# Throwaway products in TensorE's pauses, ranks from three matmuls, and a first expert round without a branch

**Profiler page.** The page is one execution under the profiler, slowest core; times in us unless marked ns, Lnnn a source line. Parts: engine busy times, 40 slices in busy tenths (PEclk is TensorE's granted clock), DMA queues, the critical chain, the costliest instruction groups (busy, mean ns, idle before and its releaser), DMA issues.

```text
span 2311.8 us, 29933 instructions
## 1 busy us (share of the span) xinstructions
PE 2145.8 (93%) x10992; PEld 1754.6 (76%) x10993; DVE 786.7 (34%) x1526; ACT 714.7 (31%) x1144; POOL 549.2 (24%) x257
## 2 busy tenths in 40 slices
PE   5999899998999999879998999988999999999857
PEld 3766467876888887657664678768999999999845
DVE  6553631255220224573546312551101111111144
ACT  4433444333651332543334433331000000000034
POOL 1322123433443443223221234411000000000012
PEclk8999999999999999989999999988999999999979
DMA  4311112332332332213211133226899999989722
GB/s 106 83 46 48 42 42 71 97 91 82 91 105 86 93 108 90 64 48 82 55 44 37 46 82 95 87 92 178 235 262 250 247 239 245 264 234 246 201 75 72
DMA packets 513135, 275.03 MB, mean 119 GB/s; under 512 B 22294, under 2 KB 505110, under 8 KB 513058
## 3 DMA queue, kind: packets, MB, share of 16 engines
q1 hardware_dynamic: 508770, 259.30, 41.6%
q0 software_dynamic: 4288, 14.71, 2.0%
HBM read 264.51 MB, written 9.44 MB: 119 GB/s over the span
## 4 chain that ended last, share of the span: by engine, by line
PE 81%; DVE 7%; issue 5%; ACT 4%; DMA 1%; POOL 1%; DVEq 0%; ACTq 0%; POOLq 0%; SPq 0%
PE ps L1185 25%; PE ps L822 15%; PE ps L824 15%; PE ps L823 15%; PE ps L899 3%; PE ps L874 3%; PE ps L886 2%; DVE rstd L1892 1%; DVE tmp L2375 1%; POOL w_lo L720 1%; ACT w_hi L1409 1%; DVE tmp L1908 1%; DMA x_tok<-in_x_dram 1%; PE ps L963 0%; DVE h_lo L1902 0%
## 5 line engine op out<-in xcount | busy, mean ns | idle before, releaser
L720 POOL TENSOR_TENSOR w_lo<-w_raw,w_hi 128x1024 fp32r<-128x1024 f32 (+3 forms) x211 | 515.4, 2443 | 1130.8 <-ACT w_hi L1409 1130.8
L822 PE MATMUL ps<-h_hi,w_hi 128*128 128x512 f32 x1240 | 516.2, 416 | 68.7 <-DVE h_lo L1902 36.3
L824 PE MATMUL ps<-h_hi,w_lo 128*128 128x512 f32 x1240 | 491.9, 397 | 0.0
L823 PE MATMUL ps<-h_lo,w_hi 128*128 128x512 f32 x1240 | 491.7, 397 | 0.0
L1409 ACT ACTIVATE w_hi<-w_raw 128x1024 fp32r<-128x1024 f32 (+1 forms) x211 | 242.4, 1150 | 580.7 <-PE ps L824 580.6
L822 PEld LDWEIGHTS ps<-h_hi,w_hi 128*128 128x128 f32 x1240 | 239.6, 193 | 136.3 <-issue 67.0
L1185 PE MATMUL ps<-hg,ring_a 128*128 128x160 f32 x2048 | 287.4, 301 | 1.0 <-DVE hg L2299 1.0
L1185 PEld LDWEIGHTS ps<-hg,ring_a 128*128 128x128 f32 x2048 | 282.8, 191 | 1.2 <-issue 1.1
L824 PEld LDWEIGHTS ps<-h_hi,w_lo 128*128 128x128 f32 x1240 | 237.7, 192 | 52.0
L823 PEld LDWEIGHTS ps<-h_lo,w_hi 128*128 128x128 f32 x1240 | 238.8, 193 | 50.0 <-issue 5.7
L2281 DVE TENSOR_TENSOR ga<-silu,ps 128x160 f32<-128x160 f32 x88 | 28.2, 321 | 357.3 <-PE ps L1185 357.3
(11 more groups left out here) (271 smaller groups left out, 2630.1 us busy)
## 6 DMA issues: line engine op xcount, KB each, us to landing
w_raw<-in_w_in_dram SPq DMA_DIRECT2D x92, 512.0 KB, 3.7
ring_a<-in_w_exp_gate_dram SPq DMA_DIRECT2D x64, 512.0 KB, 4.9
ring_a<-in_w_exp_up_dram SPq DMA_DIRECT2D x64, 512.0 KB, 4.8
ring_b<-in_w_exp_down_dram SPq DMA_DIRECT2D x32, 704.0 KB, 6.5
ring_a<-in_w_exp_down_dram SPq DMA_DIRECT2D x32, 704.0 KB, 7.9
ring_b<-in_w_exp_gate_dram SPq DMA_DIRECT2D x24, 512.0 KB, 5.7
ring_b<-in_w_exp_up_dram SPq DMA_DIRECT2D x24, 512.0 KB, 5.5
w_raw<-in_w_ffn_gate_dram SPq DMA_DIRECT2D x22, 512.0 KB, 3.8
```

Of the source, the lines that this page charges most:

```text
L720: nc.gpsimd.tensor_tensor(w_lo[:, s, 0:n * width], w_raw[:, s, 0:n * width], w_hi[:, s, 0:n * width].bitcast(F32), ALU.subtract).then_inc( ...
L822: nc.tensor.matmul(dst, wh, hi[:, k, :], start=(first and i == 0), stop=False)
L823: nc.tensor.matmul(dst, wh, lo[:, k, :], start=False, stop=False)
L824: matmul = nc.tensor.matmul(dst, wl, hi[:, k, :], start=False, stop=(last and i == n - 1))
```

**Starting point.**

| what | value |
|---|---|
| time, median of 3 runs | 2311.54 us (2311.09 to 2311.95) |
| the profiled execution: its own time / its span | 2313.63 us / 2311.8 us |
| TensorE busy | 2145.8 us, 93% of the span |
| VectorE / ScalarE / GpSimd busy | 786.7 / 714.7 / 549.2 us |
| mean granted TensorE clock | 0.967 |
| TensorE idle until a normed chunk (`h_lo`) was ready | 36.3 us in 8 waits, the longest 10.4 us |
| TensorE idle until expert outputs were combined (`first_tok`) | 16.5 us in 3 waits, the longest 14.7 us |
| the two ones products of the first norm start at | 24.72 and 26.56 us |

**Reference program.**

```python
for i in range(2):
    h = rmsnorm(x, mix_norm[i])
    ...                                  # three token mixers, merged
    x = x + merged @ w_out[i]
    h = rmsnorm(x, ffn_norm[i])
    if i % 2 == 0:
        x = x + swiglu(h, w_ffn_gate[j], w_ffn_up[j], w_ffn_down[j])
    else:
        logits = h @ w_router[j]
        top_val, top_idx = lax.top_k(logits, 2)
        top_w = softmax(top_val)         # combine: top_w at the two chosen experts
        for e in range(8):
            y = y + combine[..., e:e+1] * swiglu(h, w_gate[e], w_up[e], w_down[e])
        x = x + y
    g = sigmoid(rmsnorm(x, ple_norm[i]) @ w_ple_gate[i])
    x = x + g * (p[i] @ w_ple_proj[i])
return rmsnorm(x, final_norm)
```

**Modification.** Four things change. TensorE computes products of the identity matrix with a constant into a free bank of PSUM, whose results nobody reads, at a number of places (`keep_busy(n, bank)`). VectorE adds up the choice masks of the token blocks, so that the ranks take three matmuls instead of fourteen. The first half of the embedding product stays ahead of the selection of tokens, the second half moves behind the selection for expert 0, with other banks for both. The first expert round is written out without its branch on every engine, and the loop with the branch covers the three that may follow.

```diff
-PP_BANKS = ((0, 1, 2, 3, 4, 5, 6, 0), (4, 7, 0, 1, 2, 3, 4, 7))
+PP_BANKS = ((0, 1, 2, 3, 4, 5, 6, 0), (7, 0, 1, 2, 3, 6, 7, 0))
...
+            def keep_busy(n, bank):
+
+                for _ in range(n):
+                    nc.tensor.matmul(ps[:, bank, :], ident, const[:, K_BIAS:K_BIAS + T], start=True, stop=True)
...
             for l in range(DEPTH):
+                if l == 0:
+                    keep_busy(2, 1)
                 norm_total()
+                keep_busy(7 if l else 4, 1)
...
                 first_units((5, 0))
+                keep_busy(3, 2)
...
+                keep_busy(1, 2)
                 pe.wait_ge(x_upd, t.x_upd.now())
                 norm_total()
...
                 t.plo_ready.add(2)
+                keep_busy(4, 2)
...
                         first_units((0, 1))
+                        keep_busy(3, 2)
...
-                    for b in range(TB):
-                        for before_b in range(b + 1):
-                            lhs = const[:, K_BEFORE:K_BEFORE + P] if before_b == b else ones
-                            nc.tensor.matmul(ps[:, 5, b * EXPERTS:(b + 1) * EXPERTS], lhs, route[:, 3, before_b, :],
-                                             start=(before_b == 0), stop=(before_b == b))
-                    for b in range(TB):
-                        last = nc.tensor.matmul(ps[:, 5, TB * EXPERTS:(TB + 1) * EXPERTS], ones, route[:, 3, b, :],
-                                                start=(b == 0), stop=(b == TB - 1))
+                    nc.tensor.matmul(ps[:, 5, 0:TB * EXPERTS], const[:, K_BEFORE:K_BEFORE + P], route[:, 3].rearrange("p b e -> p (b e)"),
+                                     start=True, stop=False)
+                    nc.tensor.matmul(ps[:, 5, 0:TB * EXPERTS], ones, earlier[:, 0:TB * EXPERTS], start=False, stop=True)
+                    last = nc.tensor.matmul(ps[:, 5, TB * EXPERTS:(TB + 1) * EXPERTS], ones, earlier[:, TB * EXPERTS:(TB + 1) * EXPERTS], start=True, stop=True)
                     last.then_inc(rank_done, t.rank_done.inc())
-                    embed(0), embed(1)
+                    embed(0)
                     pe.wait_ge(tops_ready, t.tops_ready.next())
-                    pe.wait_ge(pp_ready, t.pp_ready.next(KC))
...
+                    def all_experts(first_round=False):
+                        pick_tokens(0, 1)
+                        if first_round:
+                            embed(1)
+                            pe.wait_ge(pp_ready, t.pp_ready.next(KC))
+                        pick_tokens(1, EXPERTS)
+                        turn_rows()
+                        gathered_expert(first=True)
+                        with turns(pe, EXPERTS - 2, per_expert):
+                            gathered_expert()
+                        gathered_expert(last=True)
+                        turn_outputs(1)
+                        keep_busy(12, 2)
+                        for b in range(TB):
...
+                    all_experts(first_round=True)
+                    with turns(pe, ROUNDS - 1, {c: EXPERTS * n for c, n in per_expert.items()} | {t.sel_ready: EXPERTS, t.idx_done: EXPERTS, t.idx_ready: 2,
...
-                        with pe.If(pe.value_load(tops[0:1, bass.ds(r, 1)]) > 0):
...
+                        with pe.If(pe.value_load(tops[0:1, bass.ds(r + 1, 1)]) > 0):
+                            all_experts()
...
                 if l % 2 == 0:
+                    keep_busy(1, 1)
                     pe.wait_ge(x_upd, t.x_upd.now())
                     norm_total()
...
                     t.pp_ready.add(KC)
+                    keep_busy(2, 1)
                 else:
                     t.root_ready.add()
+                    keep_busy(8, 6)
                 first_units((2, 3))
+                keep_busy(4, 1)
...
+                keep_busy(2 if l % 2 else 4, 1)
                 pe.wait_ge(x_upd, t.x_upd.now())
...
-                V.tensor_tensor(route[:, 3], route[:, 4], route[:, 7], ALU.add).then_inc(mask_ready, t.mask_ready.inc())
+                V.tensor_tensor(route[:, 3], route[:, 4], route[:, 7], ALU.add).then_inc(dve_step, t.dve_step.inc())
+                V.memset(earlier[:, 0:EXPERTS], 0.0).then_inc(dve_step, t.dve_step.inc())
+                for b in range(TB):
+                    dve.wait_ge(dve_step, t.dve_step.now())
+                    add = V.tensor_tensor(earlier[:, (b + 1) * EXPERTS:(b + 2) * EXPERTS], earlier[:, b * EXPERTS:(b + 1) * EXPERTS], r(3, b), ALU.add)
+                    if b < TB - 1:
+                        add.then_inc(dve_step, t.dve_step.inc())
+                add.then_inc(mask_ready, t.mask_ready.inc())
```

More of the change, by code:

```diff
@@ L1 @@
-from contextlib import ExitStack, contextmanager
+from contextlib import ExitStack, contextmanager, nullcontext
 import numpy as np
@@ L380, in build_trunk @@
         dest_f = at("dest_f", [P, 2, TB], F32, at3 + 5312)
+        earlier = at("earlier", [P, (TB + 1) * EXPERTS], F32, at3 + 5440)
         within, share = at("within", [P, 2, TB], F32, at3 + 5376), at("share", [P, 2, TB], F32, at3 + 5408)
@@ L682, in _ @@
                     sp.wait_ge(unit_done, loads.now(back=2))
[L683 to L696, removed]
@@ new lines, in all_experts @@
+                    def all_experts():
+                        with turns(sp, EXPERTS, {e_loads: EXPERT_UNITS}) as e:
+                            pick = lambda w: w[l // 2, bass.ds(e, 1)].rearrange("o k n -> (o k) n")
+                            gate_w, up_w, down_w = pick(a["w_exp_gate"]), pick(a["w_exp_up"]), pick(a["w_exp_down"])
+                            with turns(sp, FB // 3, {e_loads: RING}) as f:
+                                for n in range(3):
+                                    load_expert(2 * n, cols(gate_w, KC, f * (3 * P) + n * P), KC)
+                                    load_expert(2 * n + 1, cols(up_w, KC, f * (3 * P) + n * P), KC)
+                            for n in range(FB % 3):
+                                load_expert(2 * n, cols(gate_w, KC, (FB - FB % 3 + n) * P), KC)
+                                load_expert(2 * n + 1, cols(up_w, KC, (FB - FB % 3 + n) * P), KC, 2 if n == FB % 3 - 1 else 1)
+                            for m in range(KC):
+                                load_expert((2 * FB + m) % RING, cols(down_w, FB, m * P), FB, 1 if m else 0)
@@ L698, in _ @@
+                    all_experts()
+                    with turns(sp, ROUNDS - 1, {e_loads: EXPERTS * EXPERT_UNITS}) as r:
+                        with sp.If(sp.value_load(tops[0:1, bass.ds(r + 1, 1)]) > 0):
+                            all_experts()
                 ahead = l % 2
@@ L756, in _ @@
                     for r in range(ROUNDS):
-                        with pool.If(pool.value_load(tops[0:1, r:r + 1]) > 0):
+                        with pool.If(pool.value_load(tops[0:1, r:r + 1]) > 0) if r else nullcontext():
                             def gather_rows(e):
@@ L1224, in turn_outputs, with pick_tokens @@
                     t.yhi_ready.add(), t.ylo_ready.add()
-                def pick_tokens():
-                    for e in range(EXPERTS):
+                def pick_tokens(e0, e1):
+                    for e in range(e0, e1):
                         pe.wait_ge(sel_ready, t.sel_ready.next())
@@ L1237, in pick_tokens @@
                         last.then_inc(idx_done, t.idx_done.inc())
-                    t.idx_ready.add(2)
+                    t.idx_ready.add()
                 def total_squares(b):
@@ L1311, in _ @@
                                   t.y_taken: KC, t.y_turned: 4, t.yhi_ready: 2, t.ylo_ready: 2}
-                    with turns(pe, ROUNDS, {c: EXPERTS * n for c, n in per_expert.items()} | {t.sel_ready: EXPERTS, t.idx_done: EXPERTS, t.idx_ready: 2,
-                                                t.z_ready: TB, t.z_turned: 2 * TB, t.tokens_added: TB, t.sq_part: TB, t.sum_part: TB}) as r:
-                        with pe.If(pe.value_load(tops[0:1, bass.ds(r, 1)]) > 0):
[L1315 to L1334, removed]
@@ new lines, in all_experts @@
+                    def all_experts(first_round=False):
[12 more added lines that the diff above has]
+                        for b in range(TB):
+                            pe.wait_ge(z_ready, t.z_ready.next())
+                            if b == 3:
+                                pe.wait_ge(tokens_added, t.tokens_added.now(back=2))
+                            for half in range(2):
+                                for k in range(KC // 2):
+                                    last = nc.tensor.transpose(ps[:, 2 * (b % 3) + half, k * P:(k + 1) * P],
+                                                               first_tok[:, b, (half * (KC // 2) + k) * P:(half * (KC // 2) + k + 1) * P], ident)
+                                last.then_inc(z_turned, t.z_turned.inc())
+                            t.tokens_added.add()
+                            if b:
+                                total_squares(b - 1)
+                        total_squares(TB - 1)
```

(85 more changed lines are left out.)

**Effect.** Faster: a run takes 0.54% less time than it did.

The changed kernel takes 2299.89 us (median of 5 runs, 2298.45 to 2300.12) against 2311.54 us before (five runs beside it, 2309.8 to 2314.99 us): ratio 0.9946, 95% interval 0.9934 to 0.9958. That is 11.65 us faster, where 23 us were forecast, and just above the range's end of 2299 us.

The account below looks back on a forecast made before the run. TensorE, busy for 93% of the span, was taken to bound the kernel. From 2311.5 us, less 16 (kept clock) and 9 (way into the experts), plus 2 (overruns), came 2288.5 us; predicted 2288 us, range 2275 to 2299.

Parts of the forecast that it names:

- 23 us were forecast: Whole kernel: 16 us from kept clock and 9 us from the way into the experts, less 2 us for overrunning throwaways.
- 14 us were forecast: All throwaway products together: 60% of the slow-clock cost behind pauses saved, 16 us, less 2 us for overruns.
- The direction, and that kept clock saves time behind a pause: TensorE's pauses: throwaways don't shorten them, VectorE sets their length, but keep the clock up for the products behind.
- Nine restarts at about 2.2 us and some 7 us more, 60% kept: 16 us: Behind pauses: some eleven slow products per restart, plus slow norm sums, transposes and expert products; 27 us, 60% of it saved.
- less 2 us for overruns: At pause ends: throwaways still running when the real operand comes cost perhaps 2 us.
- not covered: TensorE's pauses: not every one will be filled by throwaways, so only 60% of 27 us was taken.
- Throwaways that are still running cost perhaps 2 us: At pause ends: throwaways not finished when the real operand comes delay real products, about 2 us in all.
- the other side that the forecast had named: In the pauses: roughly 60 throwaways at slow clock overrun by some 30 us, time about 2330 us; slower given 0.06.
- 3.5 us from the ranks: Rank sums before the experts: about 6 us falls to 2 to 2.5 with three matmuls, saving 3.5 us.
- 9 us for the whole way into the experts: From rank sums to the experts' start: fewer rank matmuls, earlier gather and no branch save 9 us, 3.5 included.
- the other seven selections would then set the start of the experts: Way into the experts: after the earlier gather, the remaining selections and VectorE's index work set the start; 9 us taken.
- the gather would start more than 10 us earlier: Way into the experts: expert 0's selection between the embeddings and no branch bring the gather, at 1573.64 us, forward over 10 us.

**Why the kernel got faster, but by half of what was forecast.**

The main cause of the outcome: the throwaway products keep TensorE's clock up behind some pauses, and are worth 8 us where 14 us were forecast. With the throwaways alone left out the kernel took 2307.66 us, against 2299.89 us with them. The second part (ranks, order, no branch) brought about 6 us by the traces and 4.2 us by the medians (2311.86 us for the kernel before beside those 2307.66 us), where 9 us were forecast. Of the 6 us, 2.1 lie between the last two reciprocals (66.36 us before, 64.30 us without throwaways), where none of its edits stands: the clock came back 3.0 us behind the first product there, and 6.0 us before. Together that makes 14 us between the profiled spans and 11.65 us between the medians.

- **The direction, and that kept clock saves time behind a pause: right.** The forecast said that throwaways leave the pauses as long as they are and spare the slow clock behind them. Slow time fell from about 153 to 74 us. Layer 0's embedding stage and the norm behind it took 74.90 us instead of 78.45, and 78.29 again without throwaways.
- **"Nine restarts at about 2.2 us and some 7 us more, 60% kept: 16 us", less 2 us for overruns: the step that failed.** Measured 8 us net. A restart was priced by its slow products alone. Where two units share a chunk, VectorE hands over a normed chunk each 1.39 us and TensorE needs 1.36 us for it at full speed, so TensorE catches up nothing and loses 1.3 to 2.1 us per restart: 18.01 us became 16.75 us from a reciprocal to the last product in layer 1's first norm. With one unit, as in front of the router, the three slow products of a chunk take 1.28 us and hide behind the next chunk: 15.4 us at either clock. Behind the last expert the throwaways bought nothing: the clock was down again when the combined tokens came, and from there to the end of the sums it took 18.7 us with them and 19.1 us without, and 18.7 to 19.1 us in all eight profiles whatever the mean clock.
- **Pauses "not covered".** Behind layer 0's second norm the fill left 2.26 us empty and the clock fell while the first real products ran: 18.12 us instead of 18.23, no gain. It took 16.62 us with two more throwaways, where the clock stayed up, but also 16.6 us in one kernel with the same short fill, where it happened to stay up. Behind layer 0's first norm, with 3.17 us left empty, it took 17.89 us instead of 18.71, and 16.64 us in the one profile in which the clock held.
- **"Throwaways that are still running cost perhaps 2 us": right in size, but it hid where.** The eight behind the wait for the experts began at the slow clock and held the first product back by 2.6 us. Without them the last stretch between reciprocals took 64.3 and 64.5 us in two kernels, instead of 65.85 us: a loss of about 1.5 us. The kernel before, without them too, had needed 66.36 us, since its clock came back later. An overrun at the slow clock is the other side that the forecast had named; it came in this place, and at the start of the kernel in two of five profiles, and not everywhere.
- **"3.5 us from the ranks": right.** The stage up to the table of ranks fell from 29.54 to 25.87 us, 3.7 us, and by as much without throwaways.
- **"9 us for the whole way into the experts": measured 7.4 us**, 3.7 from the ranks and 3.7 from there to the first expert product; without throwaways it was 2.5 instead of the second 3.7, by a slower landing of the gathered rows. That the other seven selections would then set the start of the experts was nearly so: behind the last of them TensorE still waited 0.88 us for those rows. That the gather would start more than 10 us earlier was right only in absolute time (1573.64 to 1560.95 us). Against the ranks it moved from 19.1 to 17.6 us, since GpSimd issues it behind a weight split that waits for the second embedding half. The forecast followed TensorE's order of work and not GpSimd's. With both halves put back in front, the experts started 2.2 us later.
- **What the forecast left out: the way out.** With no branch in the first round, VectorE needs 6.0 us instead of 3.6 us to get past the rounds that don't run, and the last norm starts 2.4 us later. With the branch put back the 3.6 us returned. Removing it gained 1.4 us at the entry, so by the traces the branch's removal by itself lost about 1 us; the medians of 2301.53 and 2301.76 us don't resolve that. A likely cause is the loading of code that hasn't run before (two more transfers of instructions stand in the longer skip); that VectorE waits for it is not shown. The 4.24 us of "issue" ahead of the first selection had been booked as the branch's; without a branch 3.20 us of it remained.
- **Luck.** About 1.6 us of the gain lie in layer 0's attention, around 207 us, where no throwaway stands: before, the clock had a mean of 0.79 from 204 to 212 us, in the changed kernel 1.00, and without throwaways 0.79 again. It was 1.00 in all six profiled kernels with throwaways. How earlier throwaways bring that about is open.

A mean clock is no measure of time. The Trainium skill's page "TensorE: Matmul & The Clock Gate", section "Terms", puts the penalty of throttled time at that time times (1 - K/N), here a half. The mean granted clock is 0.970 without throwaways and 0.984 with them, which is 65 us less of slow time. By that section, an estimate, this would be 32 us. The traces give 8 us: much of the slow time lay in pauses, or where another engine set the pace.

**What to carry to other kernels.**

Price a clock restart against the engine that feeds TensorE, not by its slow products: compare the stretch from the wait's end to the last product at both clocks. Fill a pause nearly to its end, with a fill that starts while the clock is still up; a fill that starts after the clock has fallen takes up to twice its time (3.78 us against 1.99) and can push the real work back. Before a difference of 1 or 2 us between two traces is put down to a change, look at the same stretch in other executions with the same code. Before moving work ahead on one engine, read the order of the engine that must act next, and look at the exit of a branch as well as at its entry.

**What the runs showed of the hardware.**

- Four throwaway products of 512 columns (eight records) took 3.60 us at full clock. The two at the start took 3.78 us at the slow clock, and 1.99 us in another kernel with the same code up to there. Whether the clock had come up by 24 us differed from execution to execution.
- A pause of 2.26 us behind 3.6 us of throwaways ended with the clock still high. In nine of ten cases it then fell under load, in the changed kernel 0.8 us after the products had begun; in one it stayed at 1.00. Where 0.55, 0.62 or 1.44 us were left empty, it stayed up in every profile.
- Skipping three rounds that don't run cost VectorE 3.6 us when the body had just run in the same loop, and 6.0 to 6.3 us when it had not; TensorE lost 4.65 us in the same place. Queue q14 moved two pieces of instructions during the longer skip and none during the shorter one.
- An indirect gather is issued by GpSimd in the order of its own work: the token numbers were ready at 1552.25 us, and the gather started at 1560.95 us, behind a weight split that ended at 1560.79 us.
